# Two operands of a two-layer block read by channels: the input, and the residual between the layers

### What is the reference?

```python
def _layer(x, norm_w, w_in, ...):                       # first layer
    h = _rmsnorm(x, norm_w)
    proj = jnp.einsum('bld,de->ble', h, w_in)           # 1024 x 4112
    aq, ak, av, az, dq, dk, dv, dz, b_f, a_f, b_b, a_b = _split_proj(proj)
    attn = neighbourhood attention(aq, ak, av) * silu(az)
    delta = chunked gated delta rule of silu(conv(dq, dk, dv)), both ways, normed, * silu(dz)
    y = jnp.einsum('ble,ed->bld', jnp.concatenate([attn, delta], axis=-1), w_out)
    return x + y

def second_block(x, norm_gain, w_in, ...):              # second layer
    h = rms_norm(x, norm_gain[layer])
    proj = jnp.einsum('bsd,dc->bsc', h, w_in[layer])    # 1024 x 10240
    ...                                                 # stick-breaking attention, retention
    merged = sigmoid(m_sb + b_merge[0]) * p_a + sigmoid(m_ret + b_merge[1]) * p_b
    return x + jnp.einsum('bsd,de->bse', merged, w_out[layer])
```

### Which lines change?

The host also gives the input transposed (`x_t`), so a slab of 128 channels by 1024 tokens is loaded as it is used. It is split unnormed; the norm's factor of each token is applied where a tile leaves PSUM: as a scale per partition where tokens are partitions, as a product with a broadcast row (`norms`, `norms2`) where channels are. The sums of squares run over partitions: ScalarE squares slabs, GpSimd adds them up, TensorE sums them with a column of ones (`xs`, `ys`) and spreads the factors by transposes (`xb`, `yb`). The first six tiles of `dz` are worked together, slab by slab. The output projection, the residual and the last projection put out tiles of channels, the output is transposed on the host, and the bias of the merge gates moves into the sigmoid. The evacuations of the `dn` and `q` blocks go from ScalarE to VectorE. Weights have 10 slots instead of 11, but for one block.

```diff
-    if BLOCKS[b][0] in "mq" or 31 <= b < 35:
+    if BLOCKS[b][0] in "mqw" or 31 <= b:
         return [(c, th) for th in range(2) for c in range(4)]
...
+    def together(b, tiles):
+        for t in tiles:
+            take(("tile", b, t))
+        for k in range(8):
+            there = 5500.0 + 2800.0 * k
+            put("xc", k, after=there)
+            put("w", k, after=there)
+            put("xq", k, after=there)
+        prepped[0], plan.clock["bus"] = 8, there
+        put("c1")
+        for k in range(8):
+            plan.until(plan.known["w", k])
+            for t in tiles:
+                put("g", b, t, k)
+        put("xs")
+        plan.spawn(first_out(b))
...
-            e.dma_start(ident, masks[0]).then_inc(c_const, 16)
+            def x_load(k):
+                e.dma_start(xin(k), x_t[k * 128:(k + 1) * 128, :]).then_inc(c_x[k], 16)
             e.dma_start(nw, norm_w).then_inc(c_const, 16)
             for n in range(NRAW):
+                x_load(n)
                 load(n)
+            e.dma_start(ident, masks[0]).then_inc(c_ident, 16)
...
# TensorE
                         elif stage_of(b) == "mix":
-                            w.wait_ge(*at["st", "mix", t, 0, "lo"])
+                            w.wait_ge(*at["st", "mix", t[1] * 4 + 3, 0, "lo"])
...
+                elif kind == "ys":
+                    for j in range(4):
+                        mm = e.matmul(bank(m, 1, j), chunk(yss, 4 * th + j), one, start=True, stop=True)
+                elif kind == "yb":
+                    for j in range(4):
+                        i = 64 + 4 * th + j
+                        mm = tr(bank(m, 128, j * 128), rs[:, i:i + 1].to_broadcast([128, 128]))
...
# ScalarE
-                elif kind == "xn":
-                    e.activation(PS[:, 3072:4096], xin(t), ACT.Square, accum_out=ss[:, 72 + t:73 + t])
+                elif kind == "xc":
+                    copy(HHa[:, k, :], xin(k)).then_inc(*w.sig(*item, "hi"))
+                elif kind == "xq":
+                    e.activation(xsq[k % 2] if k else xss, xin(k), ACT.Square).then_inc(*w.sig(*item, "sq"))
-                            copy(raw(n)[:, t[1] * 512:(t[1] + 1) * 512], ps)      # dn, now on VectorE
...
# VectorE
-                    ts(xin(t), xin(t), rs[:, 72 + t:73 + t], None, ALU.mult).then_inc(*w.sig(*item, "x"))
+                    tt(HLa[:, k, :], xin(k), HHa[:, k, :].bitcast(F32), ALU.subtract).then_inc(*w.sig(*item, "lo"))
+                            tt(raw(n)[:, th * 512:(th + 1) * 512], ps, scale, ALU.mult).then_inc(*w.sig(*item, "out"))
-                        o = xt(t)[:, int(name[2]) * 512:(int(name[2]) + 1) * 512]
+                        k = int(name[2]) * 4 + t[0]
+                        o = xt(k)[:, span(t[1])]
                         tt(o, ps, o, ALU.add).then_inc(*w.sig(*item, "out"))
...
# GpSimd
+                        e.tensor_tensor(xss, xss, xsq[k % 2], ALU.add).then_inc(*w.sig(*item, "a"))
-                        dma(out[t * 128:(t + 1) * 128, cb * 512:(cb + 1) * 512], ot[n_o % 4], c_ot[n_o % 4])
+                        dma(out[c0:c0 + 128, span(t[1])], ot[n_o % 4], c_ot[n_o % 4])
...
+        "x_t": a["x"].T,
-    return np.asarray(r.results[0]["out_0"]).reshape(1, 1024, 1024)
+    return np.asarray(r.results[0]["out_0"]).T.reshape(1, 1024, 1024)
```

More of the change, by code:

```diff
@@ L149, with slot_of @@
 X_LAST = len(X) - 1
-EV_READ = {"dz": "z", "na0": "ss", "na1": "ss", "na2": "ss", "na3": "ss"}
+def slot_of(n):
+    first = 8 * len(X)
+    return n % XSLOT if n < first else n % NSLOT if n < first + 8 else (n + 3) % XSLOT
+PRIOR = {n: max([m for m in range(n) if slot_of(m) == slot_of(n)], default=-1) for n in range(8 * len(BLOCKS))}
+X1_ORDER = [(th, 4 * i + c) for i in range(2) for th in range(2) for c in range(4)]
+EV_READ =EV_READ = {"dz": "z", "na0": "ss", "na1": "ss", "na2": "ss", "na3": "ss"}
 COLS = ((0, 24, 0), (8, 32, 288), (24, 32, 288), (40, 24, 672))
@@ L200, in signals @@
         return [("pe", "done")] if k == 7 else [("pe", "free")] if t == tiles_of(b)[-1] else []
+    if kind == "yq":
+        return [("act", "sq")] + [("pool", "a")] * (a[1] > 0)
+    if kind == "xq":
+        return [("act", "sq")] + [("pool", "a")] * (a[0] > 0)
     if kind == "ev":
+        if BLOCKS[a[0]][:2] == "dn" or BLOCKS[a[0]][0] == "q":
+            return [("dve", "out")]
         if BLOCKS[a[0]] == "dz":
@@ L258, in signals @@
         "mz": [("pool", "o")],
-        "xm": [("act", "sq"), ("pool", "r"), ("dve", "x")],
+        "yc": [("act", "hi"), ("dve", "lo")],
+        "ys": [("pe", "s"), ("dve", "c"), ("pool", "r")],
+        "yb": [("pe", "t"), ("act", "out")],
         "sn": [("dve", "mb")],
@@ L397, in schedule @@
     place = {}
-    state = {"ring": list(range(6)), "n": 0, "open": None}
+    state = {"ring": list(range(7)), "n": 0, "open": None}
     holder = {}
@@ L452, in bank_free @@
         if before:
+            if before[:2] == ("tile", 0):
+                plan.drain(has("ev", *before[1:]))
             if before[0] == "tile":
@@ L455, in bank_free, with first_out @@
             plan.until(plan.known.get(before, 0.0))
+    def together(b, tiles):
[14 more added lines that the diff above has]
+        plan.spawn(first_out(b))
+    def first_out(b):
+        for t in range(8):
+            yield has("xs")
+            yield has("g", b, t, 7)
+            slot(("ev", b, t), "stg", 3)
+            put("ev", b, t)
+            plan.now[0] += 1200.0
+            if t in (1, 3):
+                yield
+                put("xb", t // 2)
+            yield
+        put("dg")
     def gemm(b, ready=None, after=None):
         tiles = tiles_of(b)
-        for t in tiles:
+        if BLOCKS[b] == "dz":
+            together(b, tiles[:6])
+        for t in tiles[6:] if BLOCKS[b] == "dz" else tiles:
             if ready:
@@ L492, in gemm @@
                 after(t)
-            if not end and prepped[0] < 8 * b + NSLOT:
+            if not end and PRIOR.get(prepped[0], 8 * b) < 8 * b:
                 prep(True)
[L498 to L509, removed]
     put("c0")
     put("dnc")
[L513 to L518, removed]
     def na_side(p):
@@ L836, in schedule, with x1_norms, x1_split @@
     use_ring(list(range(8)))
[L838 to L844, removed]
-            yield
[L847 to L851, removed]
+    def x1_norms():
+        for th, k in X1_ORDER:
+            yield has("ed", BLOCK[f"wo{k // 4}"], (k % 4, th))
+            put("yq", th, k)
+            yield
+            if k == 7:
+                for kind in ("ys", "yb"):
+                    take((kind, th))
+                    put(kind, th)
+                    yield
+    def x1_split():
+        for th in range(2):
+            for k in range(8):
+                yield has("ed", BLOCK["wo1"], (3, th))
+                put("yc", th, k)
+                yield
     put("xr")
+    plan.spawn(x1_norms())
+    plan.spawn(x1_split())
     gemm(BLOCK["wo0"])
-    plan.spawn(norm_mid())
-    plan.spawn(turn_mid())
-    gemm(BLOCK["wo1"], None, todo.append)
+    gemm(BLOCK["wo1"])
     put("sm")
     def h2_ready(t):
-        plan.drain(has("st", "h2", t, 1))
+        plan.drain(has("yc", t // 4, 7))
     def sb_side(h):
@@ L1210, in build @@
         ring_a, ring_z = ([SUB0[:, i * 512:(i + 1) * 512] for i in range(o, o + 3)] for o in (0, 3))
-        h2 = [area.take(1024) for _ in range(3)]
-        junk = area.take(1024)
+        ysq, yss = [area.take(512) for _ in range(2)], area.take(1024)
+        norms2 = WHF[:, XSLOT * 1024:(XSLOT + 1) * 1024]
         ring_b = [TM[:, 0, i * 1024:(i + 1) * 1024] for i in range(4)]
@@ L1240, in u4, with xt, span, xin @@
             return a.rearrange("p (u c) -> p u c", c=128)
[L1242 to L1246, removed]
+        def xt(k):
+            return TM[:, k // 4, (k % 4) * 1024:(k % 4 + 1) * 1024]
+        def span(th):
+            return slice(th * 512, (th + 1) * 512)
+        def xin(k):
+            return TM[:, 1 + k // 4, (k % 4) * 1024:(k % 4 + 1) * 1024]
+        xsq, xss = [TM[:, 0, i * 1024:(i + 1) * 1024] for i in range(2)], TM[:, 0, 2048:3072]
+        norms = WHF[:, XSLOT * 1024:(XSLOT + 1) * 1024]
         def merged(k, th):
@@ L1693, in _ @@
                         mm.then_inc(*w.sig(*item, "free"))
+                elif kind == "xs":
+                    w.wait_ge(*at["c0", "one"])
+                    w.wait_ge(*at["xq", 0, "sq"])
+                    w.wait_ge(*at["xq", 7, "a"])
+                    for t in range(8):
+                        mm = e.matmul(bank(7, 1, t), chunk(xss, t), one, start=True, stop=True)
+                    mm.then_inc(*w.sig(*item, "s"))
+                elif kind == "xb":
+                    w.wait_ge(c_ident, 16)
+                    w.wait_ge(*at["xs", "r"])
+                    if a[0]:
+                        w.wait_ge(*at["xb", 0, "out"])
+                    for j in range(4):
+                        i = 72 + 4 * a[0] + j
```

(64 more changed lines are left out.)

241 lines of the change are left out of this document (147 added, 94 removed).

### What did one profiled run look like?

The page is one execution under the profiler, slowest core; times in us unless marked ns, Lnnn a source line. Parts: engine busy times, 40 slices in busy tenths (PEclk is TensorE's granted clock), DMA queues, the critical chain, the costliest instruction groups (busy, mean ns, idle before and its releaser), DMA issues.

```text
span 2314.4 us, 29173 instructions
## 1 busy us (share of the span) xinstructions
PE 2223.0 (96%) x11599; PEld 1815.3 (78%) x11599; DVE 1072.6 (46%) x2014; ACT 948.4 (41%) x1745; POOL 366.4 (16%) x603
## 2 busy tenths in 40 slices
PE   7999998889998899999999999999999999999998
PEld 6778776667687688888887788787888888888886
DVE  4344444353347444566545665555614342433441
ACT  4455544343455233555455554653313232233220
POOL 3200112361702210000000000003301211010111
PEclk9999989789689899999999999999999999999999
DMA  5522335344663322112111211112121111344232
GB/s 162 194 82 65 91 96 167 92 129 106 208 211 96 137 91 79 38 37 75 36 46 33 68 60 46 37 46 69 50 78 47 45 55 47 126 132 164 91 105 87
DMA packets 171384, 209.76 MB, mean 91 GB/s; under 512 B 36576, under 2 KB 124752, under 8 KB 169712
## 3 DMA queue, kind: packets, MB, share of 16 engines
q1 hardware_dynamic: 150752, 141.51, 19.6%
q0 software_dynamic: 20496, 66.39, 9.1%
HBM read 150.41 MB, written 53.77 MB: 88 GB/s over the span
## 4 chain that ended last, share of the span: by engine, by line
PE 87%; ACT 4%; DVE 3%; POOL 2%; DMA 2%; issue 1%; SPq 0%; POOLq 0%; DVEq 0%; ACTq 0%
PE PS L1687 12%; PE PS L1689 12%; PE PS L1688 12%; PE PS L1681 9%; PE PS L1683 9%; PE PS L1682 9%; PE PS L1653 5%; PE PS L1962 3%; PE PS L1941 3%; PE PS L1745 2%; PE PS L1771 2%; PE PS L1994 1%; PE PS L2007 1%; PE PS L1802 1%; ACT TM L2016 1%
## 5 line engine op out<-in xcount | busy, mean ns | idle before, releaser
L1687 PE MATMUL PS<-WH,HH 128*128 128x512 f32 x1344 | 548.8, 408 | 14.5 <-DVE WK L2420 10.5
L1689 PE MATMUL PS<-WH,HL 128*128 128x512 f32 x1344 | 530.0, 394 | 0.0
L1688 PE MATMUL PS<-WH,HH 128*128 128x512 f32 x1344 | 529.1, 394 | 0.0
L1681 PE MATMUL PS<-HH,WH 128*128 128x512 f32 (+1 forms) x976 | 400.1, 410 | 3.0 <-DVE WH L2387 3.0
L1683 PE MATMUL PS<-HH,WH 128*128 128x512 f32 (+1 forms) x976 | 384.2, 394 | 0.0
L1682 PE MATMUL PS<-HL,WH 128*128 128x512 f32 (+1 forms) x976 | 383.7, 393 | 0.0
L1687 PEld LDWEIGHTS PS<-WH,HH 128*128 128x128 f32 x1344 | 256.0, 190 | 72.5 <-DVE WK L2420 12.1
L1689 PEld LDWEIGHTS PS<-WH,HL 128*128 128x128 f32 x1344 | 255.4, 190 | 55.9
L2387 DVE SCALAR_TENSOR_TENSOR WH<-RAW,WK,WH 128x512 fp32r<-128x512 f32 (+2 forms) x248 | 179.4, 745 | 253.6 <-ACT WH L2016 252.4
L1688 PEld LDWEIGHTS PS<-WH,HH 128*128 128x128 f32 x1344 | 256.4, 191 | 46.6
L2016 ACT ACTIVATE TM<-PS 128x512 f32<-128x512 f32 (+3 forms) x285 | 153.9, 555 | 328.7 <-PE PS L1689 206.5
(11 more groups left out here) (307 smaller groups left out, 2894.6 us busy)
## 6 DMA issues: line engine op xcount, KB each, us to landing
RAW<-in_w_in SPq DMA_DIRECT2D x200, 256.0 KB, 3.0
RAW<-in_w_out SPq DMA_DIRECT2D x32, 256.0 KB, 3.4
sig_d<-WK POOLq DMA_DIRECT2D x32, 256.0 KB, 2.3
WK<-sig_d POOLq DMA_DIRECT2D x32, 256.0 KB, 3.1
WK<-in_rpb POOLq DMA_DIRECT2D x16, 480.0 KB, 4.5
RAW<-in_w_in SPq DMA_DIRECT2D x32, 192.0 KB, 2.9
dnc_d<-TM SPq DMA_DIRECT2D x12, 512.0 KB, 3.3
TM<-dnc_d SPq DMA_DIRECT2D x10, 512.0 KB, 5.1
```

Source lines behind the costliest of these rows:

```text
L1681: e.matmul(ps, wh, hh, start=k == 0, stop=False)
L1687: e.matmul(ps, hh, wt[:, 0:width], start=k == 0, stop=False)
L1688: e.matmul(ps, hh, wt[:, 512:512 + width], start=False, stop=False)
L1689: mm = e.matmul(ps, hl, wt[:, 0:width], start=False, stop=k == 7)
```

### What were the times without the change?

| | before |
|---|---|
| time, median of 3 (us) | 2308.28 (2306.36 to 2313.4) |
| profiled execution: time / span (us) | 2316.21 / 2314.4 |
| busy: PE, VectorE, ScalarE, GpSimd | 96%, 46%, 41%, 16% |
| chain that ended last: PE, ScalarE, VectorE, GpSimd, DMA | 87%, 4%, 3%, 2%, 2% |
| 0 to 16 us: PE busy, DMA | 1.94 us, 228 GB/s |
| 16 to 69 us: PE busy, granted clock | 52.29 of 53 us, 1.00 |
| 69 to 250 us: PE busy, VectorE busy | 177.30, 78.12 of 181 us |
| 800 to 860 us (`wo0`, `wo1`): PE busy, granted clock | 60.00 of 60 us, 1.00 |
| VectorE multiply-add of the convolution, 128x1022 and 128x1023 | x48, median 1281 ns |
| mean granted TensorE clock | 0.965 |

### Did it help?

About level: a run takes 0.39% less time than it did.

| | before | after |
|---|---|---|
| time, median of 20 runs each (us) | 2313.51 (2306.36 to 5516.39) | 2304.14 (2295.80 to 2312.01) |
| ratio after / before, 95% interval | | 0.9961 (0.9952 to 0.9970) |
| profiled execution: time / span (us) | 2316.21 / 2314.4 | 2295.85 / 2294.1 |
| mean granted TensorE clock of it | 0.965 | 0.975 |

A forecast was written before the change was run, and what follows sets the result against it. The prediction took TensorE to bound the kernel where the change acts, at full clock. About 10 us saved at the start and 5 in the middle, totalled as 15 to 16 us, gave 2292 us, range 2279 to 2306.

The forecast's parts named there:

- the two terms written down, 10 and 5: Savings claimed: about 10 us by the second block's start, and 5 us in the middle, at the residual.
- The first product near 10 us, 6 us earlier: Start: without transposes or norm ahead, the first product comes near 10 us instead of 16.31, 6 us earlier.
- Seven groups of transposes out of the first block, 6 us, and 2 us of sums and broadcasts back: First block: seven transpose groups at about 0.9 us go, about 6 us; sums and broadcast transposes return about 2 us.
- The stage's net: Input stage: the second block starts near 58 us, not 68.7, about 10 us saved.
- The 10 us of the start kept to the end: Whole kernel: the start's about 10 us counts fully in the total of 15 to 16 us.
- The middle, 5 us: Residual: eight transpose groups at 0.87 us leave the chain, 7 us out, 2 us back, 5 us saved.
- Evacuations that move from ScalarE to VectorE, one weight slot fewer and the last projection by channels are about neutral: Whole kernel: these three side changes together were claimed to cost or gain about nothing.
- Nothing about the clock: TensorE was taken to be at full clock in both changed stretches; no term for a clock change.
- The strongest way to the other side: Convolution's blocks: VectorE's evacuations hold PSUM banks, TensorE waits 1 us at some 25 tiles, about 2318 us; chance of slower 0.08.

The follow-up runs named there:

- The residual's side alone: Kernel before plus only output projection, residual, second operand and last projection by channels, 10 weight slots behind the output projection: 2312.41 us, ratio 1.0001.
- the input's side alone: Kernel before plus only input by channels, first six tiles together, factors at evacuation, 10 weight slots up to the output projection: 2302.30 us, ratio 0.9958.

### Why was the prediction right or wrong?

The direction was right and the size was not: 9.4 us measured, 2313.51 to 2304.14, where 16 were forecast from 2308.28 (the two terms written down, 10 and 5, make 15). The time lies within the range given, 2279 to 2306, near its slow end. Of the 12 us between the 2292 forecast and the 2304.14 measured, 5 are the base: three runs of the kernel before had a median of 2308.28 us, 20 have 2313.51. The main cause of the missing gain is the eleventh weight slot, which the change gives to the row of norm factors. The kernel before, with ten slots and nothing else changed, took 2318.33 us beside 2311.32 (8.5 us more by the ratio of the runs), and its second layer was 1166.6 us long instead of 1160.1, the 1166.7 of the changed kernel. Some 1.7 us of this is the clock (the second layer had 6.8 us at a granted clock of 0.50 in place of 3.4), which leaves 5. Over eight traces the second layer, put at full clock by this estimate, was 1155.8 to 1158.4 us with 11 slots and 1161.9 to 1163.8 with ten. The residual's side alone, with its ten slots, measured 1.0001 times the kernel before: in its trace it saves 5.4 us around the output projections and loses 3.5 behind them. The whole times of the changed kernel show the slot less well: with 11 slots in the second layer it was 11.8 us under the kernel before, with 11 throughout 9.5, and as it stands 9.0, by the ratios, with intervals that overlap.

Step by step:

- *The first product near 10 us, 6 us earlier.* It came at 7.95 us, 8.4 earlier. The slabs of input and weights alternate in the queue, so the first pair was there sooner than the 8.23 us at which weights had been converted before.
- *Seven groups of transposes out of the first block, 6 us, and 2 us of sums and broadcasts back.* The transposes fell by 5.7 us and the sums cost 1.7, but the block became only 1.0 us shorter. GpSimd's adds of the squares held most of VectorE's splits at 2.7 to 3.4 us instead of 1.23 and 0.75, and TensorE waited; with the adds cut to 8 columns the block took 48.7 us instead of 51.4. The prediction counted the adds as free, since GpSimd is not on the path. The products at the start also follow at a pitch of 0.43 us instead of 0.23 for longer, from 7.95 to 14 us, where before it was from 16.31 to about 20 (the profile's clock column says 1.00 there; its record begins only at 14 and at 20 us). The stage's net, 9.4 us at the second block, is near the 10 forecast because the early start made up for it: two errors that offset each other, so this agreement is luck.
- *The 10 us of the start kept to the end.* Not wholly: the input's side alone, at the same granted clock of 0.91 as a kernel with the old first layer, was 8.8 us ahead at the second block and 6.0 at the output projection. In the convolution's blocks and those between them TensorE waited 8.9 us with the input's side and 4.5 us without it; one wait of 1.4 us is for an evacuation on VectorE, the longest others are for squares on ScalarE (2.4 us) and a step of a norm on VectorE (2.3 us). That VectorE's new work is behind the other waits too is argued: no run gave only the evacuations back to ScalarE. The slot seems not to be: with 11 slots in the first layer too, that stretch was 711.6 us long at a clock of 0.90, with ten 705.5 at 0.91.
- *The middle, 5 us.* Right: 95.0 us became 90.3 (4.4 us less at full clock, by the estimate above), and the split and norm of the first half hid behind the second half's products.
- *"Evacuations that move from ScalarE to VectorE, one weight slot fewer and the last projection by channels are about neutral."* This is the step that failed, and in it the slot: put at nothing, it costs the second layer 5 to 7 us. With 11 slots given back to the second layer, and the evacuations left where the change put them, the layer took 1159.5 us instead of 1166.7, at the same mean clock. The evacuations were neutral in the second layer indeed, and so was the last projection (the stretch from the merge on took 281.7 and 281.8 us). The profile before held no term for the slot: it shows in no wait of the kernel before, as it is the planner's freedom, not a time. The three waits that head the list of the kernel with ten slots are for ScalarE and GpSimd, not for weights, and all waits of TensorE in its second layer are under 2 us more than before; by which path the slot acts stays open.
- *Nothing about the clock.* The mean granted clock was 0.970 over 20 runs of the changed kernel, and 0.968 and 0.967 over 28 and 16 of the kernel before. (These are other executions than the 20 of the comparison, which have no clock on record.) Over these runs of before a clock higher by 0.001 went with 1.4 to 1.6 us less. So some 3.5 us of the 9.4 came with the clock, by this estimate, and about 6 remain at an equal one. Why it is higher was not tested, and a kernel may bring its clock about itself: the one with ten slots and nothing else had 0.970 and was slower.

The strongest way to the other side was one wait of 1 us for VectorE's evacuations at each of some 25 tiles. It did not come: up to the last of the convolution's blocks TensorE waited once for one of the 24 such evacuations, 1.4 us, and the first layer gave back 3 us, not 25.

The account at one clock, then: 8.4 and 1.0 gained at the start, about 3 given back in the first layer, 4.4 gained in the middle, 4.9 lost in the second layer, which leaves 5.9; the clock's 3.5 make it 9.4, as measured (interval 6.9 to 11.1). The 3 and the 3.5 are rough, so that it comes out to the tenth is luck. Of the 16 forecast some 10 are missing at one clock, and the slot is the largest part of them.

### What carries over to other kernels?

Buffers are a term of the sum. When a change takes a slot from a prefetch ring, run the kernel before with the smaller ring and nothing else: here such a kernel was 7.0 us slower by the medians and 8.5 by the ratio, nearly as much as the whole change gained, and no row of the profile had shown it.

Work moved to an idle engine is free only if it doesn't share something with the busy ones: look at what VectorE reads at that moment before GpSimd is given adds.

Where the granted clock differs between two profiles, compare stretches of equal clock, or many runs; a pair of spans (20.3 us here) can be twice what the medians give, and one stretch of the same instructions took 696.0 us in one execution, at a mean clock of 0.93, and 705.5 in another, at 0.91.

### What did the runs show of the hardware that was not expected?

- A VectorE instruction with two inputs in SBUF took as long as the GpSimd add beside it. GpSimd's adds of 128x1024 took 2.5 to 3.2 us each, and the split of 128x512 went from 0.75 to 2.90 us, that of 128x1024 from 1.23 to 2.71 and up to 3.43; with the adds cut to 8 columns both were back at once. The Trainium skill, in "SBUF — State Buffer", section "Who interferes with whom", says that a VectorE instruction with two SBUF inputs contends with a GpSimd instruction that reads SBUF, for a port pair that is locked rather than shared by bandwidth. The trace agrees: each split that started during an add ended a fixed time after that add, 0.55 us for 128x512 and 1.08 us for 128x1024, and one that started at 17.37 us, between two adds, took 1.21 us. So VectorE waits out an instruction of GpSimd, and doesn't merely slow down.
- An evacuation on ScalarE with a scale per partition is slower than a plain one. Here are the groups of after (busy us, mean ns of one, then idle time before):

```profile
L2115 ACT ACTIVATE TM<-PS,WK 128x512 f32<-128x512 f32 x128 | 87.2, 682 | 182.0 <-PE PS L1759 181.7
L2115 ACT ACTIVATE TM<-PS 128x512 f32<-128x512 f32 x52 | 30.5, 587 | 10.6 <-PE PS L1715 10.4
```

  682 against 587 ns, 95 ns for the scale read from SBUF. The Trainium skill, in "ScalarE: Activation LUTs", section "What ACT_TABLE_LOAD costs", puts each pointer operand of an ACTIVATE at about 93 ns; the trace agrees.
- A transpose of 128x128 in float32 takes TensorE 0.109 us in a stream, though each lasts 0.27 us from start to end: eight of them are the 0.87 us that a group has in the chain of the kernel before.
